# Sample tokens leave the dense V half of two expert layers and go through gathered rows

## The edit

Of the 36 groups of eight tokens for which gates are built, the four of the sample tokens go; gates are made for the 256 prompt tokens alone, and the V products stream 256 columns. The U products still have 288, so the sample tokens' activations exist densely; GpSimd stores them to device memory by quarters. The 32 sample tokens lie on 128 partitions four times, each copy with two heads, so 32 picks of 128 rows hold all chosen rows. For every pick GpSimd issues eight indirect transfers, each of 128 pieces of 512 bytes (a row of V lies in eight pieces in the streamed layout), and one more of 128 single activations. VectorE multiplies a pick by its gate and activation and adds it to a running sum, at 32 set places in the stages down 2 and down 3; three slots hold picks that are on their way. PE then folds the four copies with eight small matmuls in down 3, and VectorE adds the result to xT. GpSimd's transfers of gates are now listed by stage, mixed with those of the picks. On PE, down 3 is unrolled where it was a loop of two passes.

```diff
-NGG = T // GT
+TP = NPROMPT
+NGG = TP // GT
...
+REP = P // NSAMP
+SPICKS = SH * TOP
+PICK_SLOTS = 3
+PICK_GROUP = 8
+FOLD_AT, ADD_AT = 24, 26
+def pick_steps():
+    at = [(5, h) for h in range(7, 32)] + [(6, h) for h in range(0, 22)]
+    out = {}
+    for n in range(SPICKS):
+        out.setdefault(at[n * len(at) // SPICKS], []).append(n)
+    return out
...
+        picked_rows = [hots[:, 0:D], hots[:, D:2 * D], view(wide, DC * T + D, D)]
...
# GpSimd
+            def save_acts(layer, q):
+                n = layer * NQ + q
+                pool.wait_ge(act_free, A0[f"U{layer}"] + (q + 1) * EQ)
...
+                pool.tensor_copy(compact[:], C[:, q % 2, :, TP:T]).then_inc(compacted, 1)
+                pool.wait_ge(compacted, n + 1)
+                dst = kept_acts[layer].rearrange("(p e t) o -> p e (t o)", p=P, e=NK)
+                pool.dma_start(dst[:, q * EQ:(q + 1) * EQ, :], compact[:]).then_inc(acts_saved, 16)
+            def fetch_acts(layer, g):
+                for col in range(g * PICK_GROUP, (g + 1) * PICK_GROUP):
+                    pool.indirect_dma_start(
+                        out=pick_act[:, col:col + 1], out_offset=None, in_=kept_acts[layer],
+                        in_offset=bass.IndirectOffsetOnAxis(ap=listed_acts[:, col:col + 1], axis=0)).then_inc(acts_back[g], 16)
+            def fetch_pick(layer, n):
+                m = layer * SPICKS + n
+                if m >= PICK_SLOTS:
+                    pool.wait_ge(picked, m - PICK_SLOTS + 1)
+                pieces = i[f"V{layer}"].rearrange("b p (r d) -> (b p r) d", d=P)
+                for c in range(DC):
+                    pool.indirect_dma_start(
+                        out=picked_rows[m % PICK_SLOTS][:, c * P:(c + 1) * P], out_offset=None, in_=pieces,
+                        in_offset=bass.IndirectOffsetOnAxis(ap=listed_rows[:, c, n:n + 1], axis=0)).then_inc(
+                            pick_landed[m % PICK_SLOTS], 16)
+            SAVE_AT = {(0, 1): 0, (1, 1): 1, (3, 1): 2, (5, 0): 3}
+            ACTS_AT = {(5, 1): 0, (5, 4): 1, (5, 8): 2, (5, 12): 3}
+            def peer(layer):
...
+                        if (nth, h) in ACTS_AT:
+                            g = ACTS_AT[nth, h]
+                            if g == 0:
+                                pool.wait_ge(picks_listed, layer + 1)
+                                pool.wait_ge(acts_saved, 16 * (layer + 1) * NQ)
+                            fetch_acts(layer, g)
+                            if g == 0:
+                                for n in range(PICK_SLOTS):
+                                    fetch_pick(layer, n)
+                        for n in PICKS.get((nth, h), []):
+                            if n + PICK_SLOTS < SPICKS:
+                                fetch_pick(layer, n + PICK_SLOTS)
...
# TensorE
+                def fold_picks():
+                    pe.wait_ge(picked, (layer + 1) * SPICKS)
...
+                    for c in range(DC):
+                        last = pe.matmul(ps[:, 6, c * NSAMP:(c + 1) * NSAMP], picked_sum[:, c * P:(c + 1) * P], fold[:],
+                                         start=True, stop=True)
...
+                            if q == NQ - 1 and 16 * it + h == FOLD_AT:
+                                fold_picks()
...
-                                last = product(ps[:, 4 + dc % 2, 0:T], h, t, C_hi[:, e, :], C_lo[:, q % 2, e, :],
+                                last = product(ps[:, 4 + dc % 2, 0:TP], h, t, C_hi[:, e, :], C_lo[:, q % 2, e, 0:TP],
...
# VectorE
+                def use_pick(n):
+                    m = layer * SPICKS + n
+                    row = picked_rows[m % PICK_SLOTS]
...
+                    dve.wait_ge(pick_landed[m % PICK_SLOTS], 16 * DC * (m // PICK_SLOTS + 1))
...
+                    dve.wait_ge(picked, m)
+                    dve.scalar_tensor_tensor(out=picked_sum, in0=row, scalar=pick_act[:, n:n + 1], in1=picked_sum,
+                                             op0=ALU.mult, op1=ALU.add).then_inc(picked, 1)
...
+                        if nth == 4 and h == 16:
+                            list_picks()
+                        for n in PICKS.get((nth, h), []):
+                            use_pick(n)
+                        if nth == len(STAGES) - 1 and h == ADD_AT:
+                            add_folded()
```

More of the change, by code:

```diff
@@ L65 @@
 FIRST = (0, 0, GR, (0, 15))
-LAST_UP = (1, 0, 14, (0, 15))
-LAST_DOWN = (1, 28, 8, (0, 12))
+LAST_UP = (1, 0, 12, (0, 15))
+LAST_DOWN = (1, 24, 8, (0, 12))
 SETS = 2
@@ L126 @@
 BIG = -3.0e38
+REP = P // NSAMP
[9 more added lines that the diff above has]
+    return out
+PICKS = pick_steps()
 TO_ACT = [("v", 12), ("u", FC), ("s0", 9), ("U0", NK), ("kt", 4 * NB), ("s1", 9), ("U1", NK)]
-TO_DVE = [("gate", FC), ("wo", DC), ("q0", HP), ("e0", 3), ("V0", NQ * DC),
-          ("qb", AC), ("k", AC), ("sc", 2), ("ps", 24), ("ob", DC), ("q1", HP), ("e1", 3),
+TO_DVE = [("gate", FC), ("wo", DC), ("q0", HP), ("e0", 2), ("V0", NQ * DC),
+          ("qb", AC), ("k", AC), ("sc", 2), ("ps", 24), ("ob", DC), ("q1", HP), ("e1", 2),
           ("V1", NQ * DC)]
@@ L205, in build @@
         warm, _ = place("warm", [P, 8])
-        halves, _ = place("halves", [P, 2, T], F16)
-        parts, _ = place("parts", [P, GATE_PARTS, T], F16)
+        halves, _ = place("halves", [P, 2, TP], F16)
+        parts, _ = place("parts", [P, GATE_PARTS, TP], F16)
         iota_twice, _ = place("iota_twice", [P, NK, 2], F16)
@@ L214, in build @@
         work = at_address("work", hots_at, [P, 5632])
-        C_hi, shared_at = place("C_hi", [P, EQ, T], F32R)
+        C_hi, shared_at = place("C_hi", [P, EQ, TP], F32R)
         cursor["at"] = hots_at + 4 * 5632
@@ L219, in build @@
         rs, _ = place("rs", [P, 3, T])
-        slots, slots_at = place("slots", [P, 3, T])
+        slots, slots_at = place("slots", [P, 3, TP])
         skT, _ = place("skT", [P, 2, 2, NK])
         sbias, _ = place("sbias", [P, SCOLS])
-        cursor["at"] = max(cursor["at"], shared_at + 4 * EQ * T)
+        cursor["at"] = max(cursor["at"], shared_at + 4 * EQ * TP)
+        compact, _ = place("compact", [P, EQ, NSAMP])
+        pick_keys, _ = place("pick_keys", [P, 2, SPICKS])
+        pick_bits, _ = place("pick_bits", [P, 3, SPICKS], U32)
+        listed_acts, _ = place("listed_acts", [P, SPICKS], U32)
+        listed_rows, _ = place("listed_rows", [P, DC, SPICKS], U32)
+        pick_gate, _ = place("pick_gate", [P, SPICKS])
+        pick_act, _ = place("pick_act", [P, SPICKS])
+        fold, _ = place("fold", [P, NSAMP])
+        token, _ = place("token", [P, 8])
         assert cursor["at"] <= nc.sbuf_usable_end
@@ L272, in build @@
         C = view(big, 0, 2, EQ, T)
+        picked_sum = view(wide, DC * T, D)
+        picked_rows = [hots[:, 0:D], hots[:, D:2 * D], view(wide, DC * T + D, D)]
+        kept_acts = [nc.dram_tensor(f"kept_acts{n}", (P * NK * NSAMP, 1), F32, kind="Internal").ap() for n in range(2)]
         gates_go = view(mid, 4096, 2, 2 * EQ, 2 * GT)
@@ L355, in build @@
         dstep = sem("dstep")
+        compacted, acts_saved = sem("compacted"), sem("acts_saved")
+        picks_listed, picked = sem("picks_listed"), sem("picked")
+        acts_back = [sem(f"acts_back{k}") for k in range(SPICKS // PICK_GROUP)]
+        pick_landed = [sem(f"pick_landed{k}") for k in range(PICK_SLOTS)]
+        picks_folded, samples_added = sem("picks_folded"), sem("samples_added")
         queries_cleared, queries_placed = sem("queries_cleared"), sem("queries_placed")
@@ L451, in load_cache @@
                         pool.dma_start(d, rows[:, odd:4:2, which, :]).then_inc(done, 16)
[L453 to L471, removed]
@@ L473, in _, with store_gates, fetch_gates @@
-            keep_gates(0, 0)
-            keep_gates(0, 1)
+            def store_gates(layer, s, n):
+                cols = (s + 1) * EQ
+                pool.wait_ge(gates_moved, (layer * SETS + s) * NGG + 2 * n + 2 + CREDIT)
+                pool.dma_start(kept[layer, s, n][:, 0:cols * 2 * GT],
+                               gates_go[:, n % 2, 0:cols, :].rearrange("p e t -> p (e t)")).then_inc(gates_saved[n % 2], 16)
+            def fetch_gates(layer, s, n):
+                half, p = n // NPIECES, n % NPIECES
+                m = (3 * layer + s) * NPIECES + n
+                if n >= IN_SLOTS:
+                    pool.wait_ge(gates_used, m - IN_SLOTS + 1)
+                pool.dma_start(gates_come[:, m % IN_SLOTS].rearrange("p e t -> p (e t)"),
+                               kept[layer, s, p][:, half * EQ * 2 * GT:(half + 1) * EQ * 2 * GT]).then_inc(
+                                   gates_back[m % IN_SLOTS], 16)
@@ new lines, in _ @@
+            SAVE_AT = {(0, 1): 0, (1, 1): 1, (3, 1): 2, (5, 0): 3}
+            ACTS_AT = {(5, 1): 0, (5, 4): 1, (5, 8): 2, (5, 12): 3}
+            def peer(layer):
+                fetched = {0: 0, 1: 0}
+                for nth, (kind, q, gates, lows, kept_of) in enumerate(STAGES):
```

(107 more changed lines are left out.)

14 lines of the change are left out of this document (8 added, 6 removed).

## The program it belongs to

```python
def peer_block(h, w_q, sub_keys, u_tab, v_tab):
    T = h.shape[0]
    q = (h @ w_q).reshape(T, PEER_HEADS, 2, D_HALF)
    s = jnp.einsum('thpe,pke->thpk', q, sub_keys).astype(jnp.float32)
    s1, i1 = lax.top_k(s[:, :, 0], PEER_TOPK)
    s2, i2 = lax.top_k(s[:, :, 1], PEER_TOPK)
    cand = (s1[..., :, None] + s2[..., None, :]).reshape(T, PEER_HEADS, PEER_TOPK * PEER_TOPK)
    top_s, top_c = lax.top_k(cand, PEER_TOPK)
    e1 = jnp.take_along_axis(i1, top_c // PEER_TOPK, axis=-1)
    e2 = jnp.take_along_axis(i2, top_c % PEER_TOPK, axis=-1)
    expert = e1 * N_KEYS + e2
    g = jax.nn.softmax(top_s, axis=-1)
    a = jnp.einsum('td,thkd->thk', h, u_tab[expert]).astype(jnp.float32)
    coef = (g * jax.nn.gelu(a)).astype(h.dtype)
    return jnp.einsum('thk,thkd->td', coef, v_tab[expert])
```

## Where the time went without the edit

| | before |
|---|---|
| time, median of 2 runs | 2313.76 us (2311.66 to 2315.87) |
| the profiled execution's own span | 2312.2 us |
| PE busy | 2255.7 us (98%) |
| PEld busy | 2113.0 us (91%) |
| DVE busy | 1445.9 us (63%) |
| ACT busy | 901.1 us (39%) |
| POOL busy | 151.0 us (7%), 272 instructions |
| chain of waits that ended last | PE 93%, DVE 3%, ACT 3%, issue 1% |
| moved by transfers | 405.62 MB, mean 175 GB/s |

### Its profile

One profiled execution on the slowest core, in us unless ns is written; L12 is line 12 of the kernel. 1 busy time (PEld: TensorE's weight loads), 2 busy tenths in 40 slices (PEclk: granted clock), 3 DMA queues, 4 the chain that ended last, 5 costly groups with the idle time before them and its releaser, 6 DMA issues.

```text
span 2312.2 us, 42165 instructions
## 1 busy us (share of the span) xinstructions
PE 2255.7 (98%) x17261; PEld 2113.0 (91%) x17261; DVE 1445.9 (63%) x2858; ACT 901.1 (39%) x1280; POOL 151.0 (7%) x272
## 2 busy tenths in 40 slices
PE   8989999999999999999999999999999999999996
PEld 5889978998999999999987698789899999999996
DVE  5566598886497555455422267988757866635543
ACT  4534312444364335334323232134435543543432
POOL 1000000001000010002031000000110001001000
PEclk9999999999999999999999999999999999999998
DMA  5424334455555674567474243345565557546442
GB/s 214 169 94 162 128 131 143 169 180 201 181 207 203 209 247 165 184 214 237 162 244 148 73 154 117 130 153 180 175 221 174 208 200 252 195 164 228 163 164 75
DMA packets 68903, 405.62 MB, mean 175 GB/s; under 512 B 9440, under 2 KB 9440, under 8 KB 29312
## 3 DMA queue, kind: packets, MB, share of 16 engines
q1 hardware_dynamic: 45936, 325.37, 41.5%
q0 software_dynamic: 22832, 78.39, 9.5%
HBM read 371.14 MB, written 32.57 MB: 175 GB/s over the span
## 4 chain that ended last, share of the span: by engine, by line
PE 93%; DVE 3%; ACT 3%; issue 1%; DMA 0%; SPq 0%; DVEq 0%; ACTq 0%
PE ps L756 21%; PE ps L757 20%; PE ps L762 20%; PE ps L746 11%; PE ps L730 3%; PE ps L976 1%; PE ps L601 1%; PE ps L603 1%; PE ps L602 1%; PE ps L898 1%; PE ps L874 1%; PE ps L644 1%; PE ps L642 1%; PE ps L646 1%; ACT C_hi L1203 1%; PE ps L697 1%
## 5 line engine op out<-in xcount | busy, mean ns | idle before, releaser
L1687 DVE TENSOR_TENSOR w_lo<-ring,w_hi 128x1024 fp32r<-128x1024 f32 x448 | 544.8, 1224 | 315.0 <-ACT w_hi L1174 300.0
L1174 ACT ACTIVATE w_hi<-ring 128x1024 fp32r<-128x1024 f32 x448 | 474.5, 1060 | 488.7 <-PE ps L757 480.2
L756 PE MATMUL ps<-C_hi,w_hi 128*128 128x288 f32 x2048 | 608.1, 297 | 10.9 <-DVE C_lo L1753 10.5
L757 PE MATMUL ps<-C_lo,w_hi 128*128 128x288 f32 x2048 | 607.0, 296 | 0.0
L762 PE MATMUL ps<-C_hi,w_lo 128*128 128x288 f32 x2048 | 606.8, 296 | 0.0
L756 PE MATMUL ps<-h_hi,w_hi 128*128 128x288 f32 x1536 | 464.4, 302 | 0.0
L757 PE MATMUL ps<-h_lo,w_hi 128*128 128x288 f32 x1536 | 453.1, 295 | 0.0
L762 PE MATMUL ps<-h_hi,w_lo 128*128 128x288 f32 x1536 | 451.5, 294 | 0.0
L756 PEld LDWEIGHTS ps<-C_hi,w_hi 128*128 128x128 f32 x2048 | 386.2, 189 | 14.8 <-DVE C_lo L1753 11.4
L757 PEld LDWEIGHTS ps<-C_lo,w_hi 128*128 128x128 f32 x2048 | 387.1, 189 | 0.0
L762 PEld LDWEIGHTS ps<-C_hi,w_lo 128*128 128x128 f32 x2048 | 385.9, 188 | 0.0
(11 more groups left out here) (259 smaller groups left out, 2657.0 us busy)
## 6 DMA issues: line engine op xcount, KB each, us to landing
ring<-in_U SPq DMA_DIRECT2D x128, 1024.0 KB, 4.9
ring<-in_V SPq DMA_DIRECT2D x128, 1024.0 KB, 4.9
mid<-kept_gates POOLq DMA_DIRECT2D x108, 256.0 KB, 4.4
kept_gates<-mid POOLq DMA_DIRECT2D x36, 512.0 KB, 2.9
ring<-in_peer_q SPq DMA_DIRECT2D x16, 1024.0 KB, 4.8
kept_gates<-mid POOLq DMA_DIRECT2D x36, 256.0 KB, 4.5
ring<-in_w_in_u SPq DMA_DIRECT2D x8, 1024.0 KB, 4.9
ring<-in_w_out SPq DMA_DIRECT2D x8, 1024.0 KB, 4.8
```

What stands on the lines that cost most here:

```text
L756: one = pe.matmul(out, w_hi[:, h % HI_SLOTS, at], hi, start=start, stop=False)
L757: two = pe.matmul(out, w_hi[:, h % HI_SLOTS, at], lo, start=False, stop=False)
L1174: act.activation(w_hi[:, k % HI_SLOTS, :], ring[:, bl % R, (k % 2) * HBLK:(k % 2 + 1) * HBLK], ACT.Copy).then_inc(hi_made, 1)
L1687: dve.tensor_tensor(w_lo[:, n % (2 * R), :], ring[:, n // 2 % R, n % 2 * HBLK:(n % 2 + 1) * HBLK], w_hi[:, n % HI_SLOTS, :], ALU.subtract) ...
```

## Measured

The edit cost 17.8% of the run time.

| | before | after |
|---|---|---|
| time, median | 2313.76 us (2 runs, 2311.66 to 2315.87) | 2724.57 us (2 runs, 2723.05 to 2726.08) |
| ratio to before | | 1.1777, 95% interval 1.1743 to 1.1811 |
| the profiled execution's own span | 2312.2 us | 2721.3 us |
| PE busy | 2255.7 us (98%) | 2290.0 us (84%) |
| DVE busy | 1445.9 us (63%) | 1490.4 us (55%) |

The kernel is 411 us slower. From the page of the kernel after: PE's share of the span, then the busy tenths and the granted clock in 40 slices of 68 us, then the chain of waits by engine and by line.

What follows compares the result with a forecast made beforehand. The prediction took TensorE's column stream to bound the V products, with GpSimd's indirect issues outlasting them after the change. Its sum was 2314 - 86 + 280 = 2508 us; it predicted 2500 us, range 2240 to 2690.

Steps and rivals of the forecast that it cites:

- 52 half blocks of 24 products: PE work per layer beside which GpSimd issues the 288 indirect transfers: products at 119 ns, 148 us.
- What the change gives back: V products, both layers: about 13 ns off each of 6144, 80 us; gate groups 8 us; fold returns about 2 us.
- What stops PE: VectorE takes picks in program order between PE's weight splits, so late picks stop PE: 140 us per layer, 280 in all.
- the price of an issue: GpSimd's indirect issue, estimated at twice a direct one: 1.0 us, so 288 us per layer.
- the stall: PE's wait per layer when 288 us of issues outlast 148 us of products: 140 us, 280 in all.
- the high end of its range: Up to 2690 us: an indirect issue of 1.3 us on GpSimd, with 512-byte pieces crowding the weight stream.
- The other side: Indirect issue no dearer than direct: some 10 us per layer stick out, near 2245 us; chance of over 2% faster 0.18.

## Afterwards

### Why the prediction was right in its direction and wrong in its size

**The main cause.** The kernel took 2724.6 us in place of 2313.8 because GpSimd needs 397 us in layer 0 and 393 us in layer 1 to issue 288 indirect transfers beside some 150 us of PE work (forecast as 52 half blocks of 24 products at 119 ns, 148 us; in layer 0 the trace lists 1259 products beside the list, 151 us at 120 ns), and VectorE takes the picks in program order between the weight splits that feed PE, so PE stands still for the difference. With one transfer per pick instead of eight, of the same rows and bytes, from a second copy of V laid out row by row, the kernel took 2285.9 us; with four, 2416.2 us; with eight transfers of a sixteenth of the bytes, 2746.8 us; with eight of a quarter of the rows, 2721.8 us. So it is the number of transfers that costs, not their bytes, and hardly their rows.

**What the change gives back was right.** Forecast were about 80 us from the narrower products, 8 us from the gates and 2 us back for the fold, so that PE alone would end near 2228 us. With the gathers left out and all else in place the kernel took 2230.4 us. The forecast that a product loses about 13 ns with 32 of its 288 columns held: products began every 120 ns in place of 132.

**What stops PE was right.** The forecast was that GpSimd's issues outlast the PE work beside them and that a late pick stops the weight splits behind it. In the trace GpSimd had no idle time in front of its gathers of V but 0.30 us each, in which it waits for nothing that the profile shows; VectorE waited up to 18.1 us for one pick; and PE waited 168 us for weight splits in these two stages of layer 0. The gates that come back by GpSimd's transfers were late in the same way, 71 us of VectorE's waiting in layer 0, which the prediction did not name.

**The step that failed is the price of an issue.** The prediction put an indirect issue at twice a direct one, 1.0 us, took that for all that it costs the list, and so had the list of 288 at 288 us and the stall at 140 us per layer. The stall measured, against the kernel with the gathers left out, is (2724.6 - 2230.4) / 2 = 247 us. The busy time was close: 1.02 to 1.18 us by line, 1.05 us on average. What the sum had no term for is a gap: in front of each indirect transfer the trace shows 0.30 us in which GpSimd is not busy and waits for nothing; the direct transfers of the kernel before show no such gap, so no row warned of it. In layer 0 the gaps make 86 of the 109 us by which the list outgrew its 288; the issues were 14 us longer in sum than forecast (302 us), and 7 us are direct transfers that stand in the same list. An issue is longer beside VectorE's work: of the 288 in layer 0, the 183 whose first 0.94 us met no VectorE instruction took 0.94 us on average, and the 22 that met a weight split alone 1.33 us. So a transfer moved the list on by 0.94 + 0.30 us at best, and by 1.35 us on average. The 397 us of the list, less 148 us, are 249 us, close to the 247 measured. The prediction knew an issue of 1.3 us, but as the high end of its range; by its own sum that gives 2680 us, and the real price lies above it.

**The other side did not come.** The forecast of a faster kernel rested on an indirect issue that costs no more than a direct one, 0.54 us. No indirect issue of the changed kernel took less than 0.94 us.

**What was thought possible and does not count.** The prediction's high end had the 512-byte pieces crowd the weight stream. With pieces of 32 bytes, 31 MB less to move, the kernel took 2746.8 us in place of 2724.6, so at this pace of issues the traffic is not what limits.

The Trainium skill, in "DMA: Bandwidth & Descriptors", section "Latency and other measured facts", puts the first byte of a transfer that GpSimd issues at about 1 us. No run here times a first byte. What the trace shows is how long GpSimd itself is busy with an issue, 0.94 us and more for an indirect one and 0.54 us for a direct one; in a list that is a price of every transfer and not a delay that overlaps.

### What to carry to other kernels

Count the gathers before the bytes. In the four kernels here that GpSimd's list limited (the changed one, and those with shorter pieces, fewer rows or four transfers per pick), an indirect transfer cost 1.3 to 1.5 us of the list on average, whether it brought 32, 512 or 1024 bytes a row, 32 rows or 128; multiply by the number of transfers and compare with the stage that is to hide them. So lay the table out such that one transfer fetches a whole row: here that turned 411 us lost into 26 us gained, for a second copy of V. Then look at the transfers that are left: the 32 small ones per layer for the activations head the chain at the start of the stages. And look who reads the gathered data in program order: a consumer that also feeds the bottleneck engine passes every late gather on to it, and a direct transfer behind a run of gathers comes late as well.

### What the runs showed of the hardware

An indirect issue takes longer beside some of VectorE's instructions. Two pieces of the changed kernel's timeline over the same stretch, GpSimd's and then VectorE's:

```profile
1002.23 1.99 POOL L522 DMA_INDIRECT hots<-in_V,listed_rows  x1 [0.30 <-issue]
1004.53 1.43 POOL L522 DMA_INDIRECT hots<-in_V,listed_rows  x1 [0.30 <-issue]
1006.26 0.94 POOL L522 DMA_INDIRECT hots<-in_V,listed_rows  x1 [0.30 <-issue]
1007.50 0.94 POOL L522 DMA_INDIRECT hots<-in_V,listed_rows  x1 [0.30 <-issue]
```

```profile
1002.19 1.22 DVE L1797 TENSOR_TENSOR w_lo<-ring,w_hi 128x1024 fp32r<-128x1024 f32 x1
1003.32 0.69 DVE L1856 TENSOR_TENSOR big<-big,mid 128x512 f32<-128x512 f32 x1
1003.92 1.22 DVE L1797 TENSOR_TENSOR w_lo<-ring,w_hi 128x1024 fp32r<-128x1024 f32 x1
1005.06 0.69 DVE L1856 TENSOR_TENSOR big<-big,mid 128x512 f32<-128x512 f32 x1
```

The two issues that ran beside weight splits and gate products took 1.99 and 1.43 us; the next two, with VectorE idle, took 0.94. VectorE shows no such loss: its weight splits took 1.222 us on average in these stages of layer 0, with the gathers and with the gathers left out. The Trainium skill, in "SBUF — State Buffer", section "Who interferes with whom", says that a VectorE instruction with two inputs in SBUF contends with a GpSimd instruction that reads SBUF. The trace agrees for TENSOR_TENSOR (the row numbers of an indirect transfer, listed_rows, lie in SBUF), 1.33 us against 0.94 us; beside the pick's own SCALAR_TENSOR_TENSOR, which has two such inputs too, 26 issues took 0.985 us on average, so there it hardly shows. That these delays come from a shared port was not tested here.

Where PE was kept waiting, the clock granted to it fell as well, to 0.72 of full speed on average between 1000 and 1337 us, in between the two levels of 1.2 and 2.4 GHz, after waits of up to 30 us. That was a consequence of the waits: with the gathers left out it was 1.00 in the same stages.
